# The factor per token of four RMS norms multiplied into the products instead of their inputs

## The diff under test

The norm phases of the first block are gone. The high and low parts are now cut from the input times the gain per feature, on ScalarE and VectorE in the same instructions that cut before. The squares, their total, the root and the spreading run beside the first three tiles of the product that follows, and the factor per token is kept as a row in SBUF. It is multiplied into the results: by VectorE as it takes the projection's banks (ScalarE copied them before), by GpSimd in SBUF for the 26 gate tiles of each layer, and by VectorE together with the relu for the MLP (ScalarE did the relu before). The first weights are fetched in the phase of the layer's parameters, and for the MLP at the end of the output product. GpSimd's copies of the latent keys come at a fixed place between its multiplications.

```diff
@@ -239,8 +239,8 @@
...
-        self.x_hi = self.in_place
-        if self.in_place is None:
+        self.x_hi = self.in_place if self.high_place is None else self.high_place
+        if self.x_hi is None:
             self.x_hi = self.ctx.enter_context(nc.sbuf_tensor(f"{name}_x_hi", [P, KD, self.tokens], F32R))
...
@@ -289,6 +289,17 @@
...
+    def round_scaled(self, act, x, ks):
+        for k in ks:
+            act.activation(self.x_hi[:, k, :], x[:, k, :], ACT.Copy, scale=self.row.gain(k)).then_inc(self.x_rounded, 1)
+    def rest_of_scaled(self, dve, x, ks):
+        for k in ks:
+            dve.wait_ge(self.x_rounded, k + 1)
+            dve.scalar_tensor_tensor(out=self.x_lo[:, k, :], in0=x[:, k, :], scalar=self.row.gain(k),
+                                     in1=self.x_hi[:, k, :].bitcast(F32), op0=ALU.mult, op1=ALU.subtract)\
+                .then_inc(self.x_ready, 1)
...
@@ -312,7 +323,69 @@
...
-def gemm(kit, name, weights, n_cols, rhs, tokens, evacuate, engine="scalar", following=None, settle=None, **places):
+class RowScale:
+    def __init__(self, kit, name, x, gain, slots, total, row):
+        self.kit, self.x, self.gain, self.slots, self.total, self.row = kit, x, gain, slots, total, row
+        self.squared, self.totalled, self.summed, self.stepped, self.rooted, self.spread, self.placed = (
+            kit.ph.sem(f"{name}_row_{s}") for s in
+            ("squared", "totalled", "summed", "stepped", "rooted", "spread", "placed"))
+        self.stat = kit.stat[:, 0:SEQ // P]
+        self.bank = kit.ps[:, 7, :]
+    def squares(self, act):
+        for k in range(KD):
+            if k >= 2:
+                act.wait_ge(self.totalled, max(1, k - 2))
+            act.activation(self.slots[k % 2], self.x[:, k, :], ACT.Square).then_inc(self.squared, 1)
+        act.activation(self.kit.stat[:, 63:64], self.kit.const("ones")[:, 0:1], ACT.Sqrt)
+    def totals(self, dve):
+        for k in range(1, KD):
+            dve.wait_ge(self.squared, k + 1)
+            if k > 1:
+                dve.wait_ge(self.totalled, k - 1)
+            first = self.slots[0] if k == 1 else self.total
+            dve.tensor_tensor(self.total, first, self.slots[k % 2], ALU.add).then_inc(self.totalled, 1)
+    def columns(self, pe):
+        pe.wait_ge(self.totalled, KD - 1)
+        for b in range(SEQ // P):
+            mm = pe.matmul(self.bank[:, b:b + 1], self.total[:, b * P:(b + 1) * P], self.kit.const("ones")[:, 0:1],
+                           start=True, stop=True)
+        mm.then_inc(self.summed, 1)
+    def mean(self, dve):
+        dve.wait_ge(self.summed, 1)
+        dve.tensor_scalar(self.stat, self.bank[:, 0:SEQ // P], 1.0 / D_MODEL, EPS, ALU.mult, ALU.add)\
+            .then_inc(self.stepped, 1)
+    def root(self, act):
+        act.wait_ge(self.stepped, 1)
+        act.activation(self.stat, self.stat, ACT.Sqrt).then_inc(self.rooted, 1)
+    def invert(self, dve):
+        dve.wait_ge(self.rooted, 1)
+        dve.reciprocal(self.stat, self.stat).then_inc(self.stepped, 1)
+    def widen(self, pe):
+        pe.wait_ge(self.stepped, 2)
+        for b in range(SEQ // P):
+            mm = pe.matmul(self.bank[:, b * P:(b + 1) * P], self.stat[:, b:b + 1].broadcast_to([P, P]),
+                           self.kit.const("ident"), start=True, stop=True)
+        mm.then_inc(self.spread, 1)
+    def keep(self, dve):
+        dve.wait_ge(self.spread, 1)
+        dve.tensor_copy(self.row, self.bank).then_inc(self.placed, 1)
+        dve.wait_ge(self.placed, 1)
+def gemm(kit, name, weights, n_cols, rhs, tokens, evacuate, engine="scalar", following=None, settle=None, row=None,
+         **places):
...
@@ -360,6 +433,10 @@
                         arriving = (lambda k: pe.wait_ge(split.x_ready, k + 1)) if first and t == 0 else None
                         split.multiply(pe, i, t, (split.x_hi, split.x_lo), banks(t), spans, arriving=arriving)\
                             .then_inc(summed, 1)
+                        if row and first and t == 1:
+                            row.columns(pe)
+                        if row and first and t == 2:
+                            row.widen(pe)
...
@@ -374,28 +451,46 @@
             @block.scalar
             def _(act):
-                split.round_weights(act, 0, 0)
-                split.round_x(act, rhs)
-                split.round_weights(act, 0, 1)
-                def turn(i, count, more):
+                if row:
+                    split.round_scaled(act, rhs, range(4))
+                    split.round_weights(act, 0, 0)
+                    split.round_scaled(act, rhs, range(4, KD))
+                    split.round_weights(act, 0, 1)
+                    row.squares(act)
+                else:
+                    split.round_weights(act, 0, 0)
+                    split.round_x(act, rhs)
+                    split.round_weights(act, 0, 1)
+                def turn(i, count, more, first=False):
                     for t in range(count):
                         if t < more:
                             act.wait_ge(summed, i * 4 + (t + 1))
                             split.round_weights(act, i, t + 2)
+                        if first and t == 0:
+                            row.root(act)
                         if engine == "scalar":
                             evacuation(act, i, t)
-                with act.Fori(0, turns) as i:
+                if row:
+                    turn(0, 4, 4, True)
+                with act.Fori(1 if row else 0, turns) as i:
                     turn(i, 4, 4)
                 turn(turns, rest, rest - 2)
             @block.vector
             def _(dve):
-                split.rest_of_weights(dve, 0, 0)
-                split.rest_of_x(dve, rhs)
-                split.rest_of_weights(dve, 0, 1)
+                if row:
+                    split.rest_of_scaled(dve, rhs, range(2))
+                    split.rest_of_weights(dve, 0, 0)
+                    split.rest_of_scaled(dve, rhs, range(2, KD))
+                    split.rest_of_weights(dve, 0, 1)
+                    row.totals(dve)
+                else:
+                    split.rest_of_weights(dve, 0, 0)
+                    split.rest_of_x(dve, rhs)
+                    split.rest_of_weights(dve, 0, 1)
                 def turn(i, count, more):
                     for t in range(count):
@@ -407,7 +502,18 @@
                             dve.wait_ge(emptied, i * 4 + (t + 1))
                             settle(dve, i, t)
-                with dve.Fori(0, turns) as i:
+                if row:
+                    split.rest_of_weights(dve, 0, 2)
+                    row.mean(dve)
+                    row.invert(dve)
+                    split.rest_of_weights(dve, 0, 3)
+                    row.keep(dve)
+                    evacuation(dve, 0, 0)
+                    evacuation(dve, 0, 1)
+                    for t in range(2, 4):
+                        split.rest_of_weights(dve, 0, t + 2)
+                        evacuation(dve, 0, t)
+                with dve.Fori(1 if row else 0, turns) as i:
                     turn(i, 4, 4)
                 turn(turns, rest, rest - 2)
...
@@ -915,14 +1022,16 @@
...
+    def place(self, n):
+        if n < 2:
+            return (slice(0, P), self.ckv) if n == 0 else (slice(0, 32), self.kpe[0:32, :])
+        return slice(0, P), self.staged[:, n % 3, :]
     def evacuate(self, act, n):
         act.wait_ge(self.summed, n + 1)
...
-        if n == 0:
-            out = self.ckv
-        elif n == 1:
-            rows, out = slice(0, 32), self.kpe[0:32, :]
-        elif n >= 5:
+        rows, out = self.place(n)
+        if n >= 5:
             act.wait_ge(self.stored[n % 3], 16 * ((n - 2) // 3))
         act.activation(out, self.banks[n % 2][rows, :], ACT.Copy).then_inc(self.emptied, 1)
@@ -934,6 +1043,12 @@
         for n in self.finished(halves):
             self.round(act, n + 2)
             self.evacuate(act, n)
+    def pool(self, pool, halves):
+        for n in self.finished(halves):
+            rows, out = self.place(n)
+            pool.wait_ge(self.emptied, n + 1)
+            pool.tensor_tensor(out, out, self.row[rows, :], ALU.mult).then_inc(self.scaled, 1)
     def dve(self, dve, halves):
...
@@ -1010,6 +1125,14 @@
...
+        @block.gpsimd
+        def _(pool):
+            for u in range(n + 1):
+                if beside and u == 3:
+                    beside.pool(pool, 1 + sum(len(gates.finished(plan[v][0] + plan[v][1])) for v in range(u)))
+                gates.pool(pool, plan[u][0])
+                gates.pool(pool, plan[u][1])
...
@@ -1146,7 +1269,7 @@
     def tensor(self, pe, u):
         if u == 1:
-            pe.wait_ge(self.gates.emptied, 2)
+            pe.wait_ge(self.gates.scaled, 2)
...
@@ -1161,6 +1284,14 @@
             dve.wait_ge(self.spread, 1)
             dve.tensor_tensor(self.kpe[rows, :], self.kit.ps[rows, 7, :], self.cos_sin[rows, :], ALU.mult)\
                 .then_inc(self.timed, 1)
```

(134 more changed lines are left out.)

## The computation

```python
D_MODEL, SEQ, DEPTH, D_FF = 1024, 512, 2, 4096

def rms_norm(x, g):
    xf = x.astype(jnp.float32)
    y = xf * lax.rsqrt(jnp.mean(xf * xf, axis=-1, keepdims=True) + EPS)
    return (y * g.astype(jnp.float32)).astype(x.dtype)

for l in range(DEPTH):
    h = rms_norm(x, g_mix[l])
    q_a, k_a, v_a, u_b, cq_c, ckv_c, kpe_c, gate_logits = jnp.split(h @ w_in[l], IN_SPLIT_POINTS, axis=-1)
    ...
    x = x + jnp.einsum('bsnd,bsnd->bsd', gates, branches) @ w_out[l]
    h = rms_norm(x, g_mlp[l])
    x = x + jnp.square(jax.nn.relu(h @ w_up[l])) @ w_down[l]
```

## The kernel as it stood

| | |
|---|---|
| time, median of 3 runs (lowest, highest) | 4974.08 us (4967.86, 4976.29) |
| the profiled execution's own time | 4968.61 us |
| its span | 4966.8 us |
| TensorE matmul busy | 4148.3 us (84%) |
| VectorE busy | 2180.6 us (44%) |
| ScalarE busy | 1514.2 us (30%) |
| GpSimd busy | 25.0 us (1%) |
| mean granted clock of TensorE | 0.903 |
| granted clock, 640 to 1020 us (first layer's MLP) | 1.00, TensorE busy 375.77 of 380 us |

### Its profile

The page is one execution under the profiler, slowest core; times in us unless marked ns, Lnnn a source line. Parts: engine busy times, 40 slices in busy tenths (PEclk is TensorE's granted clock), DMA queues, the critical chain, the costliest instruction groups (busy, mean ns, idle before and its releaser), DMA issues. The chain is left out here.

```text
span 4966.8 us, 71575 instructions
## 1 busy us (share of the span) xinstructions
PE 4148.3 (84%) x29590; PEld 3399.9 (68%) x29590; DVE 2180.6 (44%) x3607; ACT 1514.2 (30%) x2759; POOL 25.0 (1%) x45
## 2 busy tenths in 40 slices
PE   5988899979888999798948888799998457656998
PEld 4766777767666777666737777688877356545887
DVE  4474543336645333335464444433232543354434
ACT  4334422233443222325222222322222101333322
POOL 0000000000000000000000000000000000000000
PEclk8998999989998999879979998899999677767999
DMA  4331444323323433100100001111211001001332
GB/s 144 94 94 56 132 148 174 136 69 104 79 84 117 174 139 119 51 5 24 39 2 3 3 4 37 51 60 60 67 51 35 0 0 43 9 0 52 99 96 76
DMA packets 320251, 338.93 MB, mean 68 GB/s; under 512 B 25792, under 2 KB 298848, under 8 KB 313696
## 3 DMA queue, kind: packets, MB, share of 16 engines
q1 hardware_dynamic: 315808, 330.73, 20.9%
q10 hardware_dynamic: 4160, 4.19, 0.3%
HBM read 313.92 MB, written 20.97 MB: 67 GB/s over the span
## 5 line engine op out<-in xcount | busy, mean ns | idle before, releaser
L276 DVE TENSOR_TENSOR weights_lo<-weight_ring,weights_hi 128x1024 fp32r<-128x1024 f32 x370 | 453.2, 1225 | 1531.0 <-ACT weights_hi L272 1531.0
L272 ACT ACTIVATE weights_hi<-weight_ring 128x1024 fp32r<-128x1024 f32 x370 | 392.0, 1059 | 1772.6 <-PE banks L310 1684.0
L310 PE MATMUL banks<-mlp_x_lo,weights_hi 128*128 128x512 f32 (+1 forms) x1280 | 480.4, 375 | 0.0
L310 PE MATMUL banks<-mlp_hidden_hi,weights_hi 128*128 128x512 f32 (+1 forms) x1280 | 477.0, 373 | 0.0
L310 PE MATMUL banks<-mlp_hidden_lo,weights_hi 128*128 128x512 f32 (+1 forms) x1280 | 476.3, 372 | 0.0
L310 PE MATMUL banks<-mlp_hidden_hi,weights_lo 128*128 128x512 f32 (+1 forms) x1280 | 475.7, 372 | 0.0
L2391 PE MATMUL banks<-weight_ring 64*64 64x64 f32 x10368 | 342.1, 222 | 86.4 <-DVE weight_ring L2509 45.7
L2391 PEld LDWEIGHTS banks<-weight_ring 64*64 64x64 f32 x10368 | 321.2, 137 | 105.4 <-DVE weight_ring L2509 52.9
L310 PE MATMUL banks<-normed_hi,weights_hi 128*128 128x256 f32 (+1 forms) x992 | 355.1, 358 | 43.5 <-ACT normed_hi L290 39.8
L310 PE MATMUL banks<-normed_hi,weights_lo 128*128 128x256 f32 (+1 forms) x992 | 353.0, 356 | 0.0
L310 PE MATMUL banks<-mlp_x_hi,weights_hi 128*128 128x512 f32 x768 | 307.7, 401 | 27.0 <-DVE mlp_x_lo L296 27.0
(11 more groups left out here) (502 smaller groups left out, 7249.1 us busy)
## 6 DMA issues: line engine op xcount, KB each, us to landing
weight_ring<-in_w SPq DMA_DIRECT2D x64, 1024.0 KB, 5.4
mod_chunks<-in_mod_w SPq DMA_DIRECT2D x24, 2048.0 KB, 10.3
weight_ring<-in_w_in SPq DMA_DIRECT2D x41, 1024.0 KB, 5.3
weight_ring<-in_w_up SPq DMA_DIRECT2D x32, 1024.0 KB, 5.9
weight_ring<-in_w_down SPq DMA_DIRECT2D x32, 1024.0 KB, 5.0
weight_ring<-in_w_in SPq DMA_DIRECT2D x52, 512.0 KB, 4.2
weight_ring<-in_w_out SPq DMA_DIRECT2D x16, 1024.0 KB, 5.3
gate_logits_dram<-gates_staged SPq DMA_DIRECT2D x48, 256.0 KB, 4.4
```

Of the source, the lines that this page charges most:

```text
L272: act.activation(self.w_hi[:, t % 2], self._raw(t), ACT.Copy).then_inc(self.w_rounded, 1)
L276: dve.tensor_tensor(self.w_lo[:, t % 2], self._raw(t), self.w_hi[:, t % 2].bitcast(F32), ALU.subtract)\
L310: mm = pe.matmul(bank, a[:, k, :], b[:, k, t0:t0 + w], start=(k == 0 and n == 0), stop=(k == KD - 1 and n == 2))
```

## Measured

The kernel needs nearly the same time, 0.39% less.

| | before | after |
|---|---|---|
| time, median of 5 runs each (lowest, highest) | 4970.2 us (4966.23, 4976.29) | 4950.53 us (4946.81, 4956.81) |
| ratio, 95% interval | | 0.9961 (0.9946 to 0.9976) |
| the profiled execution, its span | 4968.61 us, 4966.8 us | 4956.81 us, 4954.6 us |

The kernel became 0.39% faster, 19.7 us by the medians. The profiled execution after is the slowest of its five, so the spans of the two traces lie only 12.2 us apart.

What follows compares the result with a forecast made beforehand. The prediction took TensorE to stand idle around four norms, two per layer. Its terms, 68 - 14 - 6 - 2 - 3 + 5 = 48 us gained, gave 4926 us, with a range of 4903 to 4945.

Steps and rivals of the forecast that it cites:

- The norms: At the four norms of both layers, products or cutting start some 17 us sooner each, gross 68 us.
- The products in TensorE's stream: Two small groups of products at each of four norms, four times 3.5 us, some 14 us given back at most.
- the backlog in each first quarter: In each MLP's first quarter VectorE is late with two tiles of backlog, costing 3 us; 6 in the sum.
- the handing over to the down product: MLP relu on VectorE: last hidden tile arrives about as wanted, 0.3 us at each of 8 changes; 2 in the sum.
- The steady state: In the MLP VectorE's chain needs about 4.6 us per up tile, where TensorE's tile lasts about 5.5 us.
- The prediction's rival: VectorE's MLP chain outlasts TensorE's tile: 64 up tiles lose 1.6 us each, 102 us, about 5028 us; chance of slower 0.03.
- The clock: Shorter TensorE pauses at the four norms may save 1 to 2 us of slow-clock time each; +5 in the sum.
- GpSimd's term: GpSimd's multiplications of 52 gate tiles, about 1.33 us each, lie off the path, with perhaps 3 us of disturbance.

## Looking back

### Why the prediction was right in direction and 25 us too low

The prediction was 4926 us, in a range of 4903 to 4945, a gain of 48 us on the 4974 of the kernel before's first three executions; the kernel took 4950.5, against 4970.2 before, a gain of 19.7.

**The main cause.** The change brings the first products behind the four norms 61 us nearer in all, and gives more than half of that back in the attention stages, because GpSimd now reads SBUF while VectorE works through the taps of the convolution (`scalar_tensor_tensor` instructions, 240 in all). By the two traces the attention stages of both layers lost 36.1 us. With GpSimd's multiplications cut to one column, all waits kept, the changed kernel took 4919.7 us, 30.8 less; with its key copies cut to one column it took 4942.3, 8.2 less. The taps fell from 934 to 766 ns in the first case. The traces add up: 58.9 us gained in the stages with norms, 36.1 lost in the attention stages, 7.4 lost in the MLPs, and 0.4 behind at the start leave the kernel 15.0 us ahead at the end of the first block.

**The step that failed.** The prediction said that GpSimd's 52 multiplications lie off the path and disturb by 3 us. They cost 31 us: a tap (two inputs in SBUF) that starts while a multiplication runs does not go on until that is through. In the trace after, the multiplication at 232.02 us (GpSimd's timeline) began in the middle of VectorE's cutting of the weights' rest (231.42 to 232.65) and ended at 233.78, 1.76 us later. The tap next in VectorE's queue began at 232.56 under it and took 1.76 us, the three behind it 0.74 each, and the four together 3.75 us instead of 2.73. This is not chance: ScalarE rounds the next weights and then empties the bank, so VectorE's rest of the weights, GpSimd's multiplication and whatever stands behind the rest begin in the same order at each gate tile. Behind the taps stands the adjustment of the scores, and the softmax and TensorE wait for that: TensorE's wait for the exponentials in the first layer's attention went from 7.4 to 15.6 us, and was 9.7 with the multiplications one column wide.

The copies of the latent keys, 7 per layer, missing in the sum altogether, were moved from a stretch in which VectorE was idle (217.92 to 221.88 us before, 0.62 us each) onto eight taps, which then took 8.92 us instead of 5.38. 2.5 us of these are the copies' (with the copies cut to one column the eight took 6.42), the rest is a multiplication's that lies over the same taps.

The Trainium skill, "SBUF — State Buffer", section "Who interferes with whom", says that a VectorE instruction with two SBUF inputs contends with a GpSimd instruction that reads SBUF, not with one that only writes, and calls the ports that the two engines share an exclusive lock. The runs agree: with two zero fillings per tile in place of the multiplication (1.05 us busy, no reads) the kernel took 4921.6 us with taps at 765 ns, and with the multiplication on one of the 128 partitions it took 4947.9 with taps at 932 ns. The weights' rest, also with two SBUF inputs, stayed at 1223 ns, as it had begun first and it was GpSimd that waited.

**How much of it is contention alone.** With the same kind of multiplications added to the kernel before, where nothing waits for GpSimd, the time rose by 20.0 us (one tile by itself, taps 859 ns) and by 11.9 us (two tiles, 867 ns). That shows that contention costs time without the change's waits. The two do not differ beyond their intervals (13 to 30 and 8 to 20 us by the ratios). Why the changed kernel pays 31 us is not settled: its taps are stretched more (41 us of VectorE's time, 210.3 against 169.4, where the two others have 28 and 30 more than the kernel before's 164.4), as its multiplication is longer (1.27 us where it meets nothing, against 1.04 and 1.09) and meets VectorE more often (48 of 52 lasted over 1.7 us; 40 of 52 were stretched in the others), but the waits may also carry a delay further than they would in the kernel before. By themselves the waits cost next to nothing: with the zero fillings, where all of them are kept, latent attention took 153.0 us in both layers, against 152.5 and 153.3 before. Part of the loss is paid through the clock, which no run took apart: in the first layer's window attention TensorE's busy time rose from 127.35 to 130.76 us at a granted clock of 0.92 instead of 0.94.

**The norms.** Said: the first product behind each of the four norms comes 17 us sooner. The first product came 14.4 and 13.8 us sooner at the two projections and 16.6 us at each MLP, 61.3 instead of 68. At the first projection the phase of the parameter fetch now lasts 4.8 us instead of 3.3 and a table load of 1.28 us stands in front of the first rounding; both were left out.

**The products in TensorE's stream.** Said: the two groups of products that make the factor cost up to 14 us in the four places. Measured: 0.95 and 1.05 us a time at the first projection and the first MLP, so 8 us. They run between tiles at a granted clock of 1.00; the norm's group of 1.86 us before ran at 0.50.

**The MLP.** Said: 3 us for the backlog in each first quarter and about 1 for the handing over to the down product. That is 8 us in all; the MLPs took 4.2 and 3.2 us longer than before, 2.0 of each the inserted products, so 3.4 us remain, and the profile shows 1.1 us of TensorE waiting for weights in the first one. The steady state holds, as said. The prediction's rival (VectorE's longer chain pushes every up tile beyond TensorE's, +102 us) is refuted by these 4.2 and 3.2 us and by TensorE's busy time in the first MLP, 367.41 of 370 us (before, 370.00 of 370). The row after (stretch; its length; busy time and count of PE, PEld, DVE, ACT and POOL; granted clock; DMA share and GB/s):

```profile
640.00:1010.00 370.00, 367.41 (x1667) 279.52 (x1665) 157.77 (x195) 85.32 (x95) 0.00 (x0) 1.00 0.41 143
```

**The clock.** Said: 1 to 2 us at each of four shorter pauses. It came to 0.3 us at the MLPs: the first 24 products took 8.03 us after and 8.30 before in the first one, 7.77 and 8.11 in the second. At the first projection nothing of it is seen: the granted clock stood at 0.50 for 6.2 us from the first product after and for 4.2 us before. TensorE pauses for 4.2 us before the MLP's products instead of 8.8 and finds the same granted clock, 0.50, the lower of its two levels (1.2 GHz). The stretch behind the pause, in the same columns, after:

```profile
618.40:622.20 3.80, 3.80 (x9) 3.06 (x10) 3.80 (x7) 3.80 (x7) 0.00 (x0) 0.50 0.94 397
```

and before:

```profile
630.00:633.80 3.80, 3.80 (x9) 2.99 (x10) 3.80 (x7) 2.97 (x5) 0.00 (x0) 0.50 0.93 392
```

**The sum.** The other misses nearly cancel, which is luck: 7 us less than said at the norms and 4 less from the clock (some 1 us instead of 5, if the projections are like the MLPs), 6 less paid for the inserted products and 5 less in the MLPs. What is left of the gap is GpSimd's term.

### What to carry to other kernels

"Off the path" is a statement on who waits for whom, and GpSimd can still be on the path through a neighbour: before elementwise work is given to GpSimd, look at what VectorE runs in those microseconds. If its instructions have two inputs in SBUF and something critical stands behind them in its queue, count each overlap as about one multiplication's time in VectorE's queue (1 us here; over the 52 multiplications the kernel lost 0.6 us for each), and put GpSimd's reads where VectorE is idle or reads PSUM. A change that removes idle phases is best read from the start times of the fetches that open the stages, before and after: here they show in one look that the attention stages gave the gain back.

### What the runs showed of the hardware

- A GpSimd multiplication of 128x512 float32 and a VectorE instruction with two SBUF inputs hardly overlap: one waits for the other to be through. A tap took 0.74 us free; one that began at 232.56 us under a multiplication that ended at 233.78 took 1.76, and four took 3.75 us instead of 2.73, where the multiplication alone takes 1.27.
- The hold does not shrink with the partitions: on 1 partition the multiplication took 1787 ns and the taps 932 ns, on 128 partitions 1808 and 934.
- GpSimd's writes do not slow the taps: with 96 fillings of 128x512 at 526 ns the taps were at 765 ns, as with multiplications one column wide (766).
- The wait goes both ways: GpSimd's multiplication of one column took 191 ns free and 744 ns in the median, as it begins while VectorE cuts the weights' rest (1223 ns, at most 1227, since it had begun first).
- A `scalar_tensor_tensor` whose first input is in PSUM was not stretched in the one place looked at: two adjustments of the scores, 1.29 us together from 171.69 us, kept their time under a multiplication that ran from 171.08 to 172.93.
